# A fourth plain pair, five factor low parts on VectorE, and a first down group in two passes

**Profiler page.** How to read it: one execution, slowest core, us unless ns; L and a number is a source line. 1 busy time by engine, 2 the same in 40 slices (tenths; PEclk the granted TensorE clock), 3 DMA queues, 4 the chain that set the end, 5 groups by cost and what they waited for, 6 DMA issues and landing times.

```text
span 1284.1 us, 25093 instructions
## 1 busy us (share of the span) xinstructions
PE 1208.0 (94%) x9879; PEld 1144.8 (89%) x9879; DVE 800.0 (62%) x1291; ACT 697.7 (54%) x1283; POOL 626.7 (49%) x369
## 2 busy tenths in 40 slices
PE   5899999969999998999999999999859999998998
PEld 5888999959999998999989889889859999987886
DVE  8897122899999985111545555553799999983002
ACT  7996543347666673222666565632256666673113
POOL 5433566544444435656655444329543445434441
PEclk9899999979999999999999999999889999999999
DMA  8334333214333323233221121103213433312232
GB/s 172 66 72 83 99 100 89 77 43 114 108 99 99 99 63 105 82 98 105 76 70 50 50 67 56 54 24 99 83 34 104 119 108 100 100 66 99 99 101 79
DMA packets 179541, 109.46 MB, mean 85 GB/s; under 512 B 7100, under 2 KB 173789, under 8 KB 179165
## 3 DMA queue, kind: packets, MB, share of 16 engines
q1 hardware_dynamic: 179141, 107.83, 30.4%
q10 hardware_dynamic: 288, 0.07, 0.0%
HBM read 101.59 MB, written 2.10 MB: 81 GB/s over the span
## 4 chain that ended last, share of the span: by engine, by line
PE 75%; DVE 12%; issue 7%; POOL 4%; ACT 1%; DMA 1%; SPq 0%; POOLq 0%; DVEq 0%; ACTq 0%
PE ps L1072 28%; PE ps L1249 11%; PE ps L1191 9%; PE ps L1160 9%; PE ps L981 7%; PE ps L1286 2%; PE ps L1356 1%; DVE lows L2372 1%; PE ps L935 1%; DVE wL L2344 1%; PE ps L398 1%; POOL acc L2699 1%; PE ps L927 1%; DVE FBf L2285 1%; DVE FB L2301 1%
## 5 line engine op out<-in xcount | busy, mean ns | idle before, releaser
L1072 PE MATMUL ps<-FB,wH 128*128 128x264 f32 (+1 forms) x2128 | 396.1, 287 | 29.0 <-DVE u L2350 10.7
L385 POOL TENSOR_TENSOR wL<-raw,wH 128x1024 fp32r<-128x1024 f32 (+1 forms) x106 | 254.7, 2405 | 321.2 <-ACT wH L381 295.3
L1072 PEld LDWEIGHTS ps<-FB,wH 128*128 128x128 f32 x2128 | 337.9, 193 | 32.1 <-DVE u L2350 11.1
L1072 PE MATMUL ps<-FB,wL 128*128 128x264 f32 (+1 forms) x1064 | 306.6, 288 | 0.0
L381 ACT ACTIVATE wH<-raw 128x1024 fp32r<-128x1024 f32 (+1 forms) x106 | 110.7, 1046 | 230.4 <-PE ps L1160 93.7
L1072 PEld LDWEIGHTS ps<-FB,wL 128*128 128x128 f32 x1064 | 204.3, 192 | 0.0
L2722 POOL TENSOR_TENSOR wL<-raw,wH 128x1024 fp32r<-128x1024 f32 x38 | 92.1, 2424 | 122.8 <-ACT wH L1668 122.8
L2722 POOL TENSOR_TENSOR wL<-Wsum,wH 128x1024 fp32r<-128x1024 f32 x38 | 96.2, 2533 | 95.1 <-ACT wH L1668 95.1
L2377 DVE SCALAR_TENSOR_TENSOR ps<-u,PV,ps 128x528 f32<-128x528 f32 (+1 forms) x152 | 115.2, 758 | 6.6 <-ACT ps L1750 5.4
L1249 PE MATMUL ps<-hgH,wH 128*128 128x264 f32 x384 | 83.2, 298 | 0.0
L1160 PE MATMUL ps<-act32H,wH 128*128 128x264 f32 x352 | 73.0, 289 | 7.1 <-DVE lows L2372 7.0
(11 more groups left out here) (347 smaller groups left out, 2920.0 us busy)
## 6 DMA issues: line engine op xcount, KB each, us to landing
raw<-ffn_w_up SPq DMA_DIRECT2D x88, 512.0 KB, 4.7
raw<-ffn_w_down SPq DMA_DIRECT2D x38, 512.0 KB, 3.6
raw<-attn_w_qkv SPq DMA_DIRECT2D x24, 512.0 KB, 3.8
raw<-s_w_glu SPq DMA_DIRECT2D x16, 512.0 KB, 4.0
TT<-KD SPq DMA_DIRECT2D x64, 64.0 KB, 2.4
raw<-attn_w_o SPq DMA_DIRECT2D x8, 512.0 KB, 4.0
raw<-ffn_w_down SPq DMA_DIRECT2D x8, 384.0 KB, 3.4
xb<-x SPq DMA_DIRECT2D x8, 256.0 KB
```

The lines of the kernel that those rows point to most:

```text
L385: nc.gpsimd.tensor_tensor(wL[:, slot, 0:nk], raw[:, slot % 2, 0:nk], wH[:, slot, 0:nk].bitcast(F32), ALU.subtract).then_inc(w_lo, 1)
L1072: mm = nc.tensor.matmul(ps[:, bank, 0:width], w[:, at, k, :], x[:, k], start=first and k == 0 and i == 0, stop=k == 3 and i == 2, skip_gro ...
```

**Timings so far.**

| | before |
|---|---|
| median of 3 runs | 1287.64 us (1286.35 to 1288.57) |
| time of the profiled execution | 1285.91 us |
| its span | 1284.1 us |
| TensorE busy | 1208.0 us (94%) |
| VectorE busy | 800.0 us (62%) |
| ScalarE busy | 697.7 us (54%) |
| GpSimd busy | 626.7 us (49%) |

**Reference program.**

```python
def conv_ffn(h, w_up, conv_w, conv_b, w_down):
    L = h.shape[1]
    up = h @ w_up
    up_p = jnp.pad(up, ((0, 0), (CONV_WIDTH - 1, 0), (0, 0)))
    c = conv_b + sum(conv_w[j] * up_p[:, j:j + L] for j in range(CONV_WIDTH))
    gate, val = jnp.split(c, 2, axis=-1)
    return (jax.nn.silu(gate) * val) @ w_down
```

**Patch.** Four pairs are plain and 18 go by seven products. The order in which factors are formed, rounded and subtracted changes: the low parts of B11, B21, T2, T3 and T1 are made on VectorE, those of B22 and T4 on GpSimd (before, B11 and B21 were also on GpSimd). In the first layer the first group of the down projection runs all products with the high part of the activations, and then all with the low part; P3 and P4 of the last pair stand between the first tiles of it. In the second layer P3 and P4 of the last pair, and the first products by token, are reordered. Positions in PSUM and in the weight ring move with the new number of plain pairs; those lines, and the like ones left out below, change no amount of work.

```diff
-PLAIN = 3
+PLAIN = 4
...
                 def fast(s):
 
                     y, z = free_banks(s)
                     if s == 0:
-                        pe.wait_ge(fb_hi, 7 * l + F_B11 + 1)
-                        pe.wait_ge(fb_lo_pool, 4 * l + 1)
+                        pe.wait_ge(fb_lo_dve, 5 * l + 1)
                     product("P1", s, "AA", 0, F_B11, y, True)
                     if s == 0:
-                        pe.wait_ge(fb_hi, 7 * l + F_B21 + 1)
-                        pe.wait_ge(fb_lo_pool, 4 * l + 2)
+                        pe.wait_ge(fb_lo_dve, 5 * l + 2)
...
+                def first_high(k0, k1):
+                    for kt in range(k0, k1):
+                        if kt % 8 == 0:
+                            down_unit(0, kt // 8)
+                        pe.wait_ge(act_hi, FT * l + kt + 1)
+                        for w in (wH, wL):
+                            for b, (t0, tw) in enumerate(spans_down):
+                                nc.tensor.matmul(ps[:, down_bank(0) + b, 0:tw], w[:, (nd + kt // 8) % 4, kt % 8, :],
+                                                 act32H[:, kt, t0:t0 + tw], start=kt == 0 and w is wH, stop=False)
+
+                def first_low(k0, k1):
+                    for kt in range(k0, k1):
+                        pe.wait_ge(act_lo, FT * l + kt + 1)
+                        for b, (t0, tw) in enumerate(spans_down):
+                            mm = nc.tensor.matmul(ps[:, down_bank(0) + b, 0:tw], wH[:, (nd + kt // 8) % 4, kt % 8, :],
+                                                  lows[:, low_tile(l, kt), t0:t0 + tw], start=False, stop=kt == FT - 1)
+                        if kt in (7, 15, FT - 1):
+                            mm.then_inc(w_used, 1)
+
+                first_high(0, 2)
+                third(FAST - 1)
+                first_high(2, 4)
+                fourth(FAST - 1)
+                first_high(4, 6)
+                first_high(6, FT)
+                first_low(0, FT)
...
                 residual(2)
                 ready(0)
                 products(0, 2, range(2))
+                third(FAST - 1)
                 pe.wait_ge(c11_set, FAST + FAST)
                 residual(3)
                 products(0, 3, range(2))
-                last_products()
+                fourth(FAST - 1)
                 ready(1)
                 for t in (2, 3):
                     products(1, t, range(2))
                 pe.wait_ge(c12_set, FAST + FAST)
                 pe.wait_ge(c21_set, FAST + FAST)
                 residual(0)
+                for kt in range(2):
+                    products(kt, 0, range(2))
+                ready(2)
+                for t in (2, 3, 0):
+                    products(2, t, range(2))
                 pe.wait_ge(act_set, FT + FT)
                 residual(1)
-                for kt in range(FT - 4):
-                    if kt > 1:
-                        ready(kt)
-                    for t in (2, 3, 0, 1) if kt > 1 else (0, 1):
+                for kt in range(3):
+                    products(kt, 1, range(2)).then_inc(w_used, 1)
+                for kt in range(3, FT - 4):
...
                 root(2 * l)
-                for j in range(4, 2 * PLAIN):
+                for j in range(4, 7):
                     split_hi(act, nu + j, (nu + j) % 4, (nu + j) // 2)
-                direct_top(0)
                 plain_taps(0)
-                sums_23(0)
                 factor_high(F_B11, 4)
-                factor_high(F_B21, 8)
+                factor_high(F_B21, 9)
+                split_hi(act, nu + 7, (nu + 7) % 4, (nu + 7) // 2)
                 factor_high(F_T2, 11)
                 factor_high(F_T3, 10)
-                factor_high(F_T1, 9)
-                factor_high(F_B22, 8)
+                factor_high(F_T1, 5)
+                direct_top(0)
+                factor_high(F_B22, 9)
                 factor_high(F_T4, 12)
                 plain_taps(1)
+                plain_silu(0)
+                sums_23(0)
+                plain_taps(2)
+                plain_silu(1)
                 for s in range(FAST):
...
-                    if s == 0:
-                        plain_silu(0)
...
                     if s < 2:
-                        plain_silu(s + 1)
+                        plain_silu(s + 2)
                     if s:
                         gate_in(s - 1)
                     else:
-                        plain_taps(2)
+                        plain_taps(3)
                     if more:
                         sums_23(s + 1)
                     else:
-                        tile_high(2)
+                        for kt in range(2, 4):
+                            tile_high(kt)
...
                 silu(FAST - 2)
-                for kt in range(4, 6):
+                val_in(FAST - 2)
+                tile_high(4)
+                top_right(FAST - 1)
+                for kt in range(5, 7):
                     tile_high(kt)
-                val_in(FAST - 2)
-                for kt in range(6, 10):
-                    tile_high(kt)
-                top_right(FAST - 1)
                 gate_in(FAST - 1)
-                for kt in range(10, 12):
+                for kt in range(7, 9):
                     tile_high(kt)
                 silu(FAST - 1)
+                tile_high(9)
+                val_in(FAST - 1)
+                tile_high(10)
                 down_high(2, "P3")
-                val_in(FAST - 1)
-                for kt in range(12, 16):
+                for kt in range(11, 16):
...
+                def first_factor():
+                    dve.wait_ge(fb_set, 12 * l + 4)
+                    V.tensor_tensor(factor(F_T1), FBf[:, 0, :, 0:width], factor(F_B11), ALU.subtract).then_inc(fb_set, 1)
+
                 def factors():
 
-                    b12 = FBf[:, 0, :, 0:width]
-                    dve.wait_ge(fb_set, 12 * l + 8)
-                    V.tensor_tensor(factor(F_T1), b12, factor(F_B11), ALU.subtract).then_inc(fb_set, 1)
-                    V.tensor_tensor(factor(F_T3), factor(F_B22), b12, ALU.subtract).then_inc(fb_set, 1)
                     dve.wait_ge(fb_set, 12 * l + 9)
+                    V.tensor_tensor(factor(F_T3), factor(F_B22), FBf[:, 0, :, 0:width], ALU.subtract).then_inc(fb_set, 1)
                     V.tensor_tensor(factor(F_T2), factor(F_B22), factor(F_T1), ALU.subtract).then_inc(fb_set, 1)
...
                 drain(0)
-                first_sums()
-                for ct in range(CT):
+                for ct in range(4):
+                    normed(ct)
+                first_factor()
+                for ct in range(4, CT):
                     normed(ct)
                 factors()
+                first_sums()
                 drain(1)
-                factor_low(F_T2)
-                factor_low(F_T3)
-                factor_low(F_T1)
                 n = plain_taps(0, 1)
-                sum_4(0)
+                factor_low(F_B11)
                 after(n)
                 n = plain_taps(0, 0)
-                weight_low("S1", 0)
+                factor_low(F_B21)
+                factor_low(F_T2)
                 after(n)
                 multiply(0)
                 drain(2)
+                factor_low(F_T3)
+                n = plain_taps(1, 1)
+                factor_low(F_T1)
+                after(n)
+                n = plain_taps(1, 0)
+                sum_4(0)
+                after(n)
+                multiply(1)
+                weight_low("S1", 0)
+                drain(3)
                 for s in range(FAST):
...
                     if s < 2:
-                        n = plain_taps(s + 1, 1)
+                        n = plain_taps(s + 2, 1)
                         after(n)
-                        last = plain_taps(s + 1, 0)
+                        last = plain_taps(s + 2, 0)
...
                 bottom_right(FAST - 1)
                 tile_low(3)
+                n = val_tap_1(FAST - 2)
                 tile_low(4)
-                n = val_tap_1(FAST - 2)
+                n = val_tap_0(FAST - 2, n)
                 tile_low(5)
-                n = val_tap_0(FAST - 2, n)
+                bank_multiply(FAST - 2, n)
                 tile_low(6)
-                bank_multiply(FAST - 2, n)
-                for kt in range(7, 10):
-                    tile_low(kt)
                 n = gate_tap_1(FAST - 1)
                 bottom_left(FAST - 1)
                 gate_tap_0(FAST - 1, n)
-                for kt in range(10, 12):
+                for kt in range(7, 9):
                     tile_low(kt)
                 n = val_tap_1(FAST - 1)
-                tile_low(12)
+                tile_low(9)
                 n = val_tap_0(FAST - 1, n)
-                tile_low(13)
+                tile_low(10)
                 bank_multiply(FAST - 1, n)
-                for kt in range(14, FT):
+                for kt in range(11, FT):
...
                 for j in range(4, 2 * PLAIN):
                     split_lo(pool, nu + j, (nu + j) % 4)
```

(113 more changed lines are left out.)

**Predicted.** TensorE was taken to bound the kernel almost everywhere except at the entries and exits; 6 us (entries, extra matmuls included) + 3 us (first exit) + 4 us (second exit) = 13 us less, giving 1274.5 us, range 1263 to 1284.

**Effect.** Run time went down by 1.0%.

The changed kernel takes 1274.24 us, median of 4 runs (1274.12 to 1275.94), beside 1287.59 us before: 13.35 us less, ratio 0.9900, 95% interval 0.9884 to 0.9916. The profiled executions differ by 11.9 us (spans 1284.1 and 1272.2 us). The table is worked out from the starts and ends of TensorE's matmuls in the two timelines. "Entry" runs from the first plain product of a layer to P1 of the third seven-product pair, "rest" from there to the end of the last P5, "exit" from there to the first attention product (first layer) or to the last matmul (second layer).

What follows compares the result with a forecast made beforehand.

Steps and rivals of the forecast that it cites:

- entry term: Passage from plain pairs to seven products: 3 us won per layer, 6 us in all, the extra matmuls' 2.9 us included.
- The extra pair's cost and cover: Entry: twelve more matmuls per layer, 1.4 us; TensorE gets 11.4 us of work to lay over VectorE's backlog.
- the backlog: VectorE at each entry: grows 9.9 us by four taps, a drain and a multiplication, and two low parts.
- Low parts on VectorE: Entry: two more low parts on VectorE at 2.4 us each, 4.8 us per layer, part of it waiting that may be covered.
- First exit: First layer, first down group: the high pass needs no low parts, for which TensorE waited 7.0 us; 3 us won.
- Second exit: Second layer: 12 to 30 matmuls run ahead of the 5.5 us activation wait, third product starts earlier; 4 us won.
- The way to the other side: First snapshot behind a silu on ScalarE: first sixth product waits 6 us more per layer; 1293 us; chance of slower 0.12.

**Why the prediction came out.**

The measured time is 1274.24 us against 1287.59 us before; forecast were 1274.5 us, the sum of 6 us for the two entries (from the first plain product of a layer into its seven products), 3 us for the first layer's exit (from the last P5 to the attention) and 4 us for the second layer's exit. The sum was right, and that is partly luck: by the traces these parts measured 8.2, 0.3 and 3.1 us, so that an entry term that was too small made up for a price at the exits that the sum did not have. The traced parts add up to 11.6 us, the medians differ by 13.35.

**The main cause.** TensorE lost its time where it passes from the plain pairs to the seven products, and from these to the down projection, waiting on VectorE and ScalarE; the change takes out part of both, 8.2 us at the entries and 3.4 us at the exits. Each half is faster alone: the entry (a fourth plain pair and the new order of the factors) brings 3.8 us, the new order of the two exits 6.8 us, both together 13.35 us. With the exits' order put back the kernel takes 1284.06 us, 9.8 us more; with the entry put back it takes 1281.08 us, 6.8 us more. Whether the whole is more than its halves is not settled by the medians: 2.8 us lie between, and the 95% intervals of the three ratios, 3 to 4 us wide each, do not exclude that they simply add. The traces do show that the halves bear on each other, as the fourth pair lengthens the exits by 2.9 and 3.0 us in their old order, but by 1.2 to 1.5 and at most 1.5 us in the new one. The fourth pair itself is worth 4.3 us: with three pairs and all else kept the kernel takes 1278.53 us.

**The extra pair's cost and cover: right in kind, undersized.** Twelve more matmuls per layer were forecast, and a gain at the entry because TensorE gets 11.4 us of work to lay over VectorE's backlog. The pair took 11.99 us in the first layer, the entries grew by 5.4 and 5.9 us, and the rest of the up projections shrank by 9.9 and 9.5 us: 4.6 and 3.6 us won, 8.2 us where 6 were forecast. The mis-sized term is the backlog: 9.9 us per layer were counted, of which two low parts at 2.4 us; VectorE's way to the weight low part that the first pair's P3 waits for grew by 5.4 us, and most low parts took 1.25 us. A part of the 8.2 us is the clock. Before, with waits of up to 5.4 us where the seven products begin, 49 and 54 products of the entries started 0.22 us behind the one ahead of them (granted clock at its lower level, 1.2 GHz) instead of 0.12 us (2.4 GHz); after, with waits of up to 3.7 us, 38 and 39 did. That is 26 fewer, an estimated 2.6 us.

**Low parts on VectorE: taken for a pure burden, and wrong there.** The prediction counted the two moved low parts as 4.8 us per layer against the change. With them back on GpSimd the kernel took 1280.21 us, 6.0 us more: two taps of VectorE then take 2.98 and 2.84 us instead of 0.76 beside GpSimd's three low parts.

**First exit: this step failed.** 3 us were forecast for running the first down group as a high pass and a low pass; the first layer's exit shrank by 0.3 us. The mechanism was right: with the group alone run tile by tile again the exit is 6.1 us longer and TensorE waits 10.9 us for low parts, because GpSimd, given its slots earlier, runs beside VectorE's last ones, which take 12.89 us instead of 9.09 us. The size was near too: beside the same entry with both exits in their old order, the new order shortens this exit by 3.2 us (144.7 to 141.5 us). What the step left out is that the fourth pair makes both exits longer, a term that the sum put at nothing. With four plain pairs the number of seven-product pairs is even, the last pair's weights lie in the buffer that the first down weights need, and their loads start 7.1 us ahead of the last P5's end instead of 17.1 us with three pairs. With the old exits the fourth pair's kernel lost 2.9 and 3.0 us there; the late loads alone, put into the kernel before, cost 3.3 us and lengthened the exits by 2.5 and 2.0 us. So the new order pays that back first, and shows a net gain only in the second layer. What makes the remaining 1.4 of the 5.9 us stays open.

**Second exit: right as a net number.** 4 us were forecast, 3.1 measured; the 5.5 us wait for the last activation product is gone. Here too two sizes were off and nearly cancel: beside the same entry with the old exits the new order brings 6.1 us (140.0 to 133.9 us), and the fourth pair takes 3.0 us of it. That an engine's order can be priced alone does not hold there: with only TensorE's order put back the exit was 6.6 us longer than before, since ScalarE then stood 8.04 us in front of P3's result.

**The way to the other side: its wait came, and other waits shrank by more.** Forecast as the risk was a first snapshot (ScalarE's copy of P1's result, for which the sixth product waits) queued on ScalarE behind a silu that waits for VectorE, about 6 us more per layer. ScalarE did stand 6.02 us in front of that silu in the first layer, and the first sixth product does wait for the snapshot, 3.7 us at most (7.3 us in both layers, 2.6 us before). But the waits for the second snapshot went from 4.8 to 0.4 us, and those for VectorE's first top-left sum, the first quarter of a pair's result, from 10.7 to 1.4 us.

**What to carry to other kernels.**

Where a helper engine's backlog opens a gap between two stages, work whose inputs are ready by then can be moved into the gap, even if it is slightly more work; the price is read from how far the backlog's end moves (5.4 us here), not from the sum of what was added to it. Then look for what the count of the stages sets elsewhere: an odd or even number of steps through two buffers can decide when the next stage's first loads may start (7.1 instead of 17.1 us ahead here). Orders on several engines that were changed together are to be undone together; undoing one of them prices a mismatch.

**What the runs showed of the hardware.**

VectorE and GpSimd hold each other up for whole instructions, and it works both ways. Timeline rows of the changed kernel, first exit, two moments:

```profile
481.67 2.90 POOL L386 TENSOR_TENSOR wL<-raw,wH 128x1024 fp32r<-128x1024 f32 x1 [1.78 <-ACT wH L382]
...
482.24 2.90 DVE L2400 TENSOR_TENSOR lows<-act,act32H 128x528 fp32r<-128x528 f32 x1
```

```profile
488.72 3.63 POOL L386 TENSOR_TENSOR wL<-raw,wH 128x1024 fp32r<-128x1024 f32 x1 [3.67 <-ACT wH L382]
488.78 0.69 DVE L2400 TENSOR_TENSOR lows<-act,act32H 128x528 fp32r<-128x528 f32 x1
```

In the first, VectorE's subtraction starts while GpSimd's runs, and takes 2.90 us, to 0.57 us behind GpSimd's end. In the second, VectorE is in the middle of a row of such subtractions: each still takes 0.69 us, and GpSimd's takes 3.63 us, to 2.26 us behind the end of VectorE's last one (490.09 us).

The Trainium skill ("SBUF — State Buffer", section "SBUF: two separate sides") calls the port pair that the two share an exclusive lock, kept for a whole instruction by whichever starts first. The trace agrees that whole instructions are held up; by the recorded starts it is not always the first that goes first, as GpSimd's record of the second moment begins at 488.72 us, ahead of VectorE's last two subtractions (488.78 and 489.40 us).

A row of VectorE instructions without a gap does not always keep GpSimd out. In the kernel whose first down group runs tile by tile, GpSimd's subtractions came into such a row at 484.70, 488.85 and 492.14 us and took 2.86, 2.75 and 2.33 us, and VectorE's next ones took 2.89, 2.87 and 2.33 us. What decides which engine is let in stays open.
